# The first feed-forward block of a fused two-block kernel: gate and up products with the weights stationary and the tokens moving

## What was changed

For feed-forward 0 alone, the gate and up products swap their operands: a 128x128 block of the weights is stationary and the 256 tokens move. A block of rows then takes 4 blocks of hidden columns times 3 matmuls of 256 columns, in place of 2 halves of tokens times 3 matmuls of 512. Bank 0 of the pair gets the gate, bank 1 the up, each with two blocks of 128 hidden columns by 256 tokens; that is the layout that f_hi and f_lo have. The four transposes of each step go. ScalarE and VectorE make f_hi and f_lo from glu_a in SBUF instead of a PSUM bank. TensorE waits for VectorE's product of step j-1 before it writes the pair again in step j.

```diff
+TURNED = (0,)
@@ ScalarE, step of a feed-forward
                         for tt in range(TT):
+                            if f in TURNED:
+                                act.activation(glu_s[:, tt, :], glu_bank(f, jb, 0)[:, GC * tt:GC * tt + GC], ACT.Silu)\
+                                   .then_inc(sem("sg_ready"), 1)
+                                continue
                             act.activation(glu_s[:, tt, :], glu_bank(f, jb, tt)[:, 0:GC], ACT.Silu,
                                            scale=rstd[:, tt:tt + 1] if f else 1.0).then_inc(sem("sg_ready"), 1)
...
-                        act.activation(f_hi[:, jb % 2, :, :].rearrange("p a b -> p (a b)"), bank[6 + tg % 2][:, :],
-                                       ACT.Copy).then_inc(sem("hi_t"), 1)
+                        glu_t = glu_a[:, :, :].rearrange("p a b -> p (a b)") if f in TURNED else bank[6 + tg % 2][:, :]
+                        act.activation(f_hi[:, jb % 2, :, :].rearrange("p a b -> p (a b)"), glu_t, ACT.Copy).then_inc(sem("hi_t"), 1)
@@ VectorE, step of a feed-forward
                         next_lo(0)
+                        if f in TURNED and jb:
+                            last = item["tg"] + jb - 1
+                            dve.wait_ge(sem(f"t_free{last % 2}"), last // 2 + 1 + (0 if i is None else i))
                         for tt in range(TT):
                             dve.wait_ge(sem("sg_ready"), 2 * (item["gi"] + jb) + tt + 1 + two(2))
+                            if f in TURNED:
+                                ins = dve.tensor_tensor(glu_a[:, tt, :], glu_bank(f, jb, 1)[:, GC * tt:GC * tt + GC], glu_s[:, tt, :], ALU.mult)
+                                if tt:
+                                    ins.then_inc(sem("t_done"), 1)
+                                continue
...
-                        dve.tensor_tensor(f_lo[:, jb % 2, :, :].rearrange("p a b -> p (a b)"), bank[6 + tg % 2][:, :],
+                        glu_t = glu_a[:, :, :].rearrange("p a b -> p (a b)") if f in TURNED else bank[6 + tg % 2][:, :]
+                        dve.tensor_tensor(f_lo[:, jb % 2, :, :].rearrange("p a b -> p (a b)"), glu_t,
                                           f_hi[:, jb % 2, :, :].rearrange("p a b -> p (a b)").bitcast(F32), ALU.subtract)\
                            .then_inc(sem(f"t_free{tg % 2}"), 1)
@@ TensorE, glu_unit
                     wv = [r_[:, u % RING, 512 * kk:512 * kk + 512] for r_ in (w_hi, w_lo)]
-                    for tt in range(TT):
+                    for q in range(4) if turned else []:
+                        whi, wlo = [v[:, P * q:P * q + P] for v in wv]
+                        ins = three(bank[2 * pair + q // 2][:, T * (q % 2):T * (q % 2) + T], whi, wlo, h_hi[:, kt, :], h_lo[:, kt, :],
+                                    kt == 0 and q % 2 == 0, kt == KT - 1 and q % 2 == 1)
+                    for tt in [] if turned else range(TT):
                         ins = three(bank[2 * pair + tt][:, :], h_hi[:, kt, tt * P:(tt + 1) * P], h_lo[:, kt, tt * P:(tt + 1) * P],
                                     wv[0], wv[1], kt == 0, kt == KT - 1)
@@ TensorE, step of a feed-forward
-                        glu_unit(u, 0, None, two).then_inc(sem("unit_used"), 1)
-                        if jb == 1:
-                            glu_transposes(item["tg"], item["gi"])
-                        glu_unit(u + 1, 1, None, two).then_inc(sem("unit_used"), 1)
+                        if turned and jb > 1:
+                            pe.wait_ge(sem("t_done"), item["tg"] + jb + two(1))
+                        glu_unit(u, 0, None, two, turned=turned).then_inc(sem("unit_used"), 1)
+                        if jb == 1 and not turned:
+                            glu_transposes(item["tg"], item["ga"])
+                        glu_unit(u + 1, 1, None, two, turned=turned).then_inc(sem("unit_used"), 1)
...
-                            if jb == NJ - 1 and kk == 0:
-                                glu_transposes(item["tg"] + jb, item["gi"] + jb)
+                            if jb == NJ - 1 and kk == 0 and not turned:
+                                glu_transposes(item["tg"] + jb, item["ga"] + jb)
                         ins.then_inc(sem("unit_used"), 1)
-                        if jb < NJ - 1:
-                            glu_transposes(item["tg"] + jb, item["gi"] + jb, two, 0 if i is None else i)
+                        if jb < NJ - 1 and not turned:
+                            glu_transposes(item["tg"] + jb, item["ga"] + jb, two, 0 if i is None else i)
```

More of the change, by code:

```diff
@@ L132, in begin_glu @@
         units.extend([(stage, 0, 0), (stage, 0, 1)])
-        add("gu", unit=u, sub=0, pair=pair, frees=frees)
+        f = int(stage[1]) if stage[0] == "f" else None
+        add("gu", unit=u, sub=0, pair=pair, frees=frees, f=f)
         norm_rest(norm) if inside is None else plan.extend(inside)
-        add("gu", unit=u, sub=1, pair=pair)
+        add("gu", unit=u, sub=1, pair=pair, f=f)
     def lin_out(stage, then, inside=()):
@@ L448, in make_plan @@
             item["tg"], item["hl"], item["gi"] = number("tg", NJ), number("hl", NJ), number("gi", NJ)
+            item["ga"] = number("ga", 0 if item["f"] in TURNED else NJ)
             for u in range(item["have"], min(item["unit"] + 3 * NJ + RING, len(units))):
@@ L453, in make_plan @@
         if k == "gp" and item["half"]:
-            item["gi"] = number("gi")
+            item["gi"], item["ga"] = number("gi"), number("ga")
         if k == "gt":
-            item["tg"], item["gi"] = number("tg"), count["gi"] - 1
+            item["tg"], item["ga"] = number("tg"), count["ga"] - 1
         if k in ("gu", "ffn", "nsa"):
@@ L1708, in three, with glu_unit @@
                 return pe.matmul(dst, lo, whi, start=False, stop=stop)
-            def glu_unit(u, half_, need=None, two=lambda a: 0, kks=range(4), pair=0):
+            def glu_unit(u, half_, need=None, two=lambda a: 0, kks=range(4), pair=0, turned=False):
                 pe.wait_ge(sem("raw_done"), u + 1 + two(3))
@@ L2032, in _ @@
                         pe.wait_ge(sem("x_ready"), 4 * xu[2] - 4 + item["frees"])
-                    ins = glu_unit(item["unit"], 0, item["need"], kks=kks, pair=item["pair"])
+                    ins = glu_unit(item["unit"], 0, item["need"], kks=kks, pair=item["pair"], turned=item["f"] in TURNED)
                     if item["sub"]:
@@ L2046, in step @@
                         u = item["unit"] + (2 + 3 * (jb - 1) if jb else 0)
+                        turned = f in TURNED
                         if jb == 0:
-                            glu_unit(u + 1, 1, item["need"], pair=FIRST_PAIR[f]).then_inc(sem("unit_used"), 1)
+                            glu_unit(u + 1, 1, item["need"], pair=FIRST_PAIR[f], turned=turned).then_inc(sem("unit_used"), 1)
                             return
-                        glu_unit(u, 0, None, two).then_inc(sem("unit_used"), 1)
-                        if jb == 1:
-                            glu_transposes(item["tg"], item["gi"])
-                        glu_unit(u + 1, 1, None, two).then_inc(sem("unit_used"), 1)
+                        if turned and jb > 1:
+                            pe.wait_ge(sem("t_done"), item["tg"] + jb + two(1))
+                        glu_unit(u, 0, None, two, turned=turned).then_inc(sem("unit_used"), 1)
+                        if jb == 1 and not turned:
+                            glu_transposes(item["tg"], item["ga"])
+                        glu_unit(u + 1, 1, None, two, turned=turned).then_inc(sem("unit_used"), 1)
                         u += 2
```

## What the kernel has to compute

```python
h = rms_norm(x, g_ffn_norm[l]) * (1.0 + sc_f) + sh_f          # 256 x 1024, f32
g_ff, u_ff = jnp.split(h @ w_gate_up[l], 2, axis=-1)          # 1024 x 5632, two halves of 2816
x = x + gt_f * ((jax.nn.silu(g_ff) * u_ff) @ w_down[l])       # 2816 x 1024
```

## The kernel as it stood

| | before |
|---|---|
| median of 3 runs | 1544.74 us (1544.31 to 1545.29) |
| the profiled execution | 1545.78 us, span 1543.8 us |
| mean granted TensorE clock of the profiled execution | 0.977 |
| busy, share of the span | PE 95%, PEld 76%, DVE 55%, ACT 45% |
| in the first feed-forward, 400 to 430 us | PE 30.00 us busy, PEld 24.83, DVE 14.48, ACT 12.61, granted clock 1.00 |

### Profiler output for the unedited kernel

How to read it: one execution, slowest core, us unless ns; L and a number is a source line. 1 busy time by engine, 2 the same in 40 slices (tenths; PEclk the granted TensorE clock), 3 DMA queues, 4 the chain that set the end, 5 groups by cost and what they waited for, 6 DMA issues and landing times.

```text
span 1543.8 us, 17907 instructions
## 1 busy us (share of the span) xinstructions
PE 1464.9 (95%) x6886; PEld 1167.6 (76%) x6886; DVE 851.0 (55%) x1023; ACT 688.9 (45%) x866; POOL 35.5 (2%) x53
## 2 busy tenths in 40 slices
PE   6989988899999999999999999999999887999998
PEld 3747666588888888888888888778888764688887
DVE  2676755554446544456764445566445567555453
ACT  2435444344444544444454444654444475454432
POOL 0000100000000000000000000200000020000000
PEclk8999999999999999999999999999999898999999
DMA  9853845556554655546555555555555430255562
GB/s 334 285 178 109 270 139 180 174 164 191 184 194 141 216 185 196 182 145 218 173 181 191 190 184 170 145 189 191 189 181 175 142 109 1 67 198 180 183 192 80
DMA packets 187879, 270.09 MB, mean 175 GB/s; under 512 B 8350, under 2 KB 134118, under 8 KB 187816
## 3 DMA queue, kind: packets, MB, share of 16 engines
q1 hardware_dynamic: 186448, 267.01, 52.6%
q10 hardware_dynamic: 1208, 1.94, 0.3%
q0 software_dynamic: 160, 0.26, 0.2%
HBM read 268.15 MB, written 1.05 MB: 174 GB/s over the span
## 4 chain that ended last, share of the span: by engine, by line
PE 85%; DVE 6%; ACT 4%; issue 2%; DMA 2%; SPq 1%; POOL 0%; ACTq 0%; DVEq 0%
PE bank L1706 25%; PE bank L1708 25%; PE bank L1707 25%; DVE w_lo_ring L1240 2%; PE bank L1736 2%; ACT w_hi_ring L912 1%; PE bank L1838 1%; PE bank L1867 1%; DMA arena<-in_w_mod_dram 1%; PE bank L2022 1%; PE bank L1925 1%; DMA raw_ring<-in_w_out_dram 1%; DMA raw_ring<-in_w_in_dram 1%; SPq L816 0%; DVE arena L1576 0%
## 5 line engine op out<-in xcount | busy, mean ns | idle before, releaser
L1240 DVE TENSOR_TENSOR w_lo_ring<-raw_ring,w_hi_ring 128x2048 fp32r<-128x2048 f32 x231 | 525.1, 2277 | 427.8 <-ACT w_hi_ring L1192 329.6
L1706 PE MATMUL bank<-w_hi_ring,h_hi 128*128 128x512 f32 x1360 | 548.3, 403 | 8.5 <-DVE w_lo_ring L1240 3.6
L1708 PE MATMUL bank<-w_hi_ring,h_lo 128*128 128x512 f32 x1360 | 535.4, 394 | 0.0
L1707 PE MATMUL bank<-w_lo_ring,h_hi 128*128 128x512 f32 x1360 | 535.2, 394 | 0.0
L1192 ACT ACTIVATE w_hi_ring<-raw_ring 128x2048 fp32r<-128x2048 f32 x158 | 302.6, 1915 | 295.5 <-PE bank L1708 292.2
L1706 PEld LDWEIGHTS bank<-w_hi_ring,h_hi 128*128 128x128 f32 x1360 | 258.8, 190 | 78.9 <-issue 23.7
L1708 PEld LDWEIGHTS bank<-w_hi_ring,h_lo 128*128 128x128 f32 x1360 | 258.4, 190 | 56.2
L1707 PEld LDWEIGHTS bank<-w_lo_ring,h_hi 128*128 128x128 f32 x1360 | 258.9, 190 | 50.3
L1706 PE MATMUL bank<-w_hi_ring,f_hi 128*128 128x512 f32 (+1 forms) x456 | 177.7, 390 | 0.0
L1708 PE MATMUL bank<-w_hi_ring,f_lo 128*128 128x512 f32 (+1 forms) x456 | 176.7, 388 | 0.0
L1707 PE MATMUL bank<-w_lo_ring,f_hi 128*128 128x512 f32 (+1 forms) x456 | 176.5, 387 | 0.0
(11 more groups left out here) (250 smaller groups left out, 849.0 us busy)
## 6 DMA issues: line engine op xcount, KB each, us to landing
raw_ring<-in_ffn_w_gate_up_dram SPq DMA_DIRECT2D x176, 512.0 KB
raw_ring<-in_ffn_w_down_dram SPq DMA_DIRECT2D x44, 1024.0 KB
raw_ring<-in_w_in_dram SPq DMA_DIRECT2D x22, 1024.0 KB
raw_ring<-in_w_gate_up_dram SPq DMA_DIRECT2D x44, 512.0 KB
arena<-in_w_mod_dram SPq DMA_DIRECT2D x12, 1024.0 KB, 7.9
raw_ring<-in_w_mod_dram SPq DMA_DIRECT2D x12, 1024.0 KB
raw_ring<-in_w_down_dram SPq DMA_DIRECT2D x11, 1024.0 KB
raw_ring<-in_conv_w_in_dram SPq DMA_DIRECT2D x16, 512.0 KB
```

Source lines behind the costliest of these rows:

```text
L1240: dve.tensor_tensor(w_lo[:, u % RING, 0:words], raw[:, r % RING, 0:words], w_hi[:, u % RING, 0:words].bitcast(F32), ALU.subtract).then_inc ...
L1706: pe.matmul(dst, hi, whi, start=start, stop=False)
L1707: pe.matmul(dst, hi, wlo, start=False, stop=False)
L1708: return pe.matmul(dst, lo, whi, start=False, stop=stop)
```

## Timing with the edit

Change in run time: +0.24%.

| | before | after |
|---|---|---|
| median of 20 runs | 1544.48 us (1540.95 to 1547.10) | 1547.35 us (1544.55 to 1551.87) |
| ratio of after to before | | 1.0024, 95% interval 1.0016 to 1.0032 |
| the profiled execution | span 1543.8 us, clock 0.977 | span 1544.9 us, clock 0.976 |
| first feed-forward, from its first gate matmul to the next stage's | 305.89 to 495.84 = 189.95 us | 306.48 to 498.88 = 192.40 us |

The change made the kernel slower by 2.9 us as the difference of the medians; the ratio stands for 3.7 us, with 2.5 to 4.9 by its interval. The spans of single executions differ by more than that, so the place of the loss is read from the stage and not from the span.

A forecast was written before the change was run, and what follows sets the result against it. The prediction took TensorE to bound the first feed-forward: products +4.4 us and transposes -4.9 us sum to -0.5 us, new waits nothing. It forecast 1544.5 us, no measurable change, with a range of 1542.0 to 1558.0 us.

The forecast's parts named there:

- two terms: First feed-forward, on TensorE: gate and up products 4.4 us more, eleven groups of transposes 4.9 us less.
- The new waits: First feed-forward: silu and product end within about 1.5 us, behind a down product of 5.4 us; cost nothing.
- the pace of a 256-column matmul: Gate and up products of the first feed-forward: 0.1175 us a start, 124.1 us for 1056 against 119.7 before.
- the forecast -0.5: First feed-forward: the sum of +4.4 us for the products and -4.9 us for the transposes.
- f_hi and f_lo would be ready earlier: Down products of the first feed-forward: unchanged, with their operands ready earlier; no time counted for it.
- The rival that was written down: Gate and up products: load and matmul overlap imperfectly, 0.13 us a start, 17.6 us more, 1557.4 us; chance of slower 0.35.
- the forecast of no change: Whole kernel: 1544.5 us, no measurable change; chance of staying within 0.2% 0.56.

## Review

### Why the prediction was wrong

**What decided the outcome.** Each step traded four transposes for a costlier form of the gate and up products. Without the transposes and with the products as before, a step of the feed-forward took 16.32 us, against 16.80 with them; with the turned products and no transposes it took 16.98. So the transposes gave back 0.48 us a step and the turned products cost 0.66 (0.64 in their own starts, the rest in longer first starts of the down product behind them), net +0.18 us a step and +2.0 us in eleven. This is the main cause of the 2.9 us by which the kernel became slower, and it repeats: with all five feed-forwards turned the kernel was 8.8 us slower (ratio 1.0063, interval 1.0046 to 1.0080).

**Right: what bounds the stage, and which two terms make the sum.** The prediction said that TensorE sets the pace there and only what it issues counts: products that cost more against transposes that go. After the change TensorE still had no gap in the steady steps. Leaving the transposes out of all five feed-forwards made the kernel 25.2 us faster (ratio 0.9843, interval 0.9827 to 0.9860), 5.0 us a feed-forward, so nearly all of them lay on TensorE's path. The new waits cost nothing in the steady steps, as forecast. This is the timeline of the kernel after where the next step could have waited:

```profile
418.29 0.66 ACT L1204 ACTIVATE glu_s<-bank 128x256 f32<-128x256 f32 x2 [3.85 <-PE bank L1724]
418.70 0.76 DVE L1667 TENSOR_TENSOR glu_a<-bank,glu_s 128x256 f32<-128x256 f32 x2 [1.94 <-ACT glu_s L1204]
```

Silu starts 0.2 us after the down product has begun at 418.09, and VectorE's product is done at 419.46; the down product lasts 5.5 us, so both are long done when TensorE comes back to the pair.

**Wrong: the pace of a 256-column matmul.** The prediction priced the turned gate and up products at 4.4 us more than before. It took 0.1175 us a start from a place where the stationary block has 60 columns, checked that loads of 128 columns can follow each other every 0.11 us, and concluded that the load fits behind the matmul at no cost. In the changed kernel a start took 0.1200 us. That is 2.5 ns more on 1056 starts, or 2.6 us of the 3.4 us between the forecast -0.5 and the measured +2.9. The width of the stationary block was shown to matter: with 64 columns in place of 128 throughout the same stage the pace was 0.1133, with 96 it was 0.1158. At 0.1200 the products of the feed-forward cost 7.0 us more than before, and not 4.4.

The kernel before held two hints of the right number. Around 1244 us it has pairs of bf16 matmuls with 128 stationary and 256 moving columns, which start 0.12 us apart at full clock. And its 512-column starts take 0.2267 us with 128 stationary columns, where 512 columns at 2.4 GHz are 0.2133: 0.0134 is added to each start, and on 256 columns at 2.4 GHz (0.1067) the same addition gives 0.1201. That the second working fits holds for 128 columns only. With 64 stationary columns the addition was 0.0163 at 512 moving columns (0.2296) but 0.0066 at 256 (0.1133), so it would have missed there.

The Trainium skill, page "TensorE: Matmul & The Clock Gate", section "LDWEIGHTS (loading the stationary operand)", gives a load as columns / 1.2 ns, which makes an estimate of 107 ns for 128 columns. The slope agrees here, the length does not: at full clock loads of 32, 64, 96 and 128 columns were recorded at 108, 134, 161 and 190 ns, about 0.85 ns a column on top of a constant of some 80 ns, and such records overlap each other. The Trainium skill, same page, section "Back-to-back issue gap", says that the spacing in a stream of loads and matmuls "is set by *both* ops"; the trace agrees in part: at 256 moving columns 64, 96 and 128 stationary columns gave 113, 116 and 120 ns, while at 512 moving columns 64 and 96 were no faster than 128.

**Smaller misses.** The transposes were worth 5.3 us in eleven steady steps and not 4.9: the starts behind each group ran at about 0.232 us for a while before they came back to 0.2267, and this went with them. Part of it was lost again at the end of the feed-forward, which the prediction had at nothing when it said that f_hi and f_lo would be ready earlier. Before, the last group of transposes stood between two down products; now one follows the other at once, and TensorE waits for VectorE's f_lo of the last step:

```profile
490.91 0.68 DVE L1678 TENSOR_TENSOR f_lo<-glu_a,f_hi 128x512 fp32r<-128x512 f32 x1
491.25 0.39 PE L1724 MATMUL bank<-w_hi_ring,f_lo 128*128 128x512 f32 x1
491.75 0.47 PE L1722 MATMUL bank<-w_hi_ring,f_hi 128*128 128x512 f32 x1
```

The two starts are 0.50 us apart in place of 0.23, a pause of 0.27 us.

At the entry the first 24 turned matmuls, at the low granted clock, took 5.25 us, as long as the 12 that they replace. The eight transposes of the norm behind them took 1.22 us after and 0.87 before, because the granted clock rose later against them (0.64 on average over them after, 0.91 before). Nothing shows that the change brought this 0.35 us: in the kernel with all five feed-forwards turned they took 0.80 us, at a granted clock of 1.00.

The stage's measured +2.45 us is thus about +2.0 from eleven steps, less 0.16 because 24 of the 1056 starts ran at the low clock and cost no more there, +0.27 for the pause and +0.35 for the transposes of the norm. These figures come from one trace of each kernel. The remaining 0.4 us to the 2.9 of the medians is not located; it is less than the width of the interval.

**The rival that was written down** comes nearest to what happened: load and matmul do not overlap perfectly, with 0.13 us a start and 1557.4 us. Its direction was right and its size was not, 0.1200 against 0.13. The smallest extra was enough, since the two terms nearly cancel. The time of 1547.35 us lies in the stated range of 1542.0 to 1558.0 us; the forecast of no change missed the sign, which hung on 2.5 ns. The forecast of 1544.5 us also lies 0.3 us above its own sum, which gives 1544.74 - 0.5 = 1544.2.

**Open.** Why 128 columns give 0.1200 is not settled. Among 64, 96 and 128 columns the pace grows with the width, but over all widths seen with 256 moving columns it does not: 32 columns had 0.1177 us, 48 had 0.1133, 60 had 0.1175, 64 had 0.1133, 96 had 0.1158 and 128 had 0.1200. The values for 32, 48 and 60 are from stretches of a dozen to two dozen starts and may hold a slower beginning; the others held through the whole stage. With 96 columns the single distances alternate between 0.113, 0.117 and 0.120. So that the load is the longer of the two at 128 columns is a reading and not shown; the runs do not show at which point of a load the next matmul is let go.

### What to carry to other kernels

When an operand swap halves the moving width, the number of starts doubles, and so does what each start costs beyond its columns; take the pace from a row, or from a small kernel, that has both the same moving and the same stationary width. An addition read at another moving width need not carry over: with 128 stationary columns it was 13 ns at 512 and at 256 moving columns, with 64 it was 16 ns and 7 ns. Ask also what the work that goes was covering: here a wait of 0.27 us for VectorE lay behind the last group of transposes. A swap that saves transposes by halving the moving width wins only if the transposes are worth more than the doubled addition: here 0.48 us against 0.66 us a step. Where two terms cancel within a few tenths of a per cent, an error of 2 ns in the pace decides the sign, and leaving out each term in a kernel of its own shows it.

### What the runs showed of the hardware

At the low granted clock the addition is gone. The first gate and up matmuls run at a granted clock of 0.50, which is 1.2 GHz. The kernel before there:

```profile
306.88 0.63 PE L1708 MATMUL bank<-w_hi_ring,h_lo 128*128 128x512 f32 x1
...
310.72 0.63 PE L1708 MATMUL bank<-w_hi_ring,h_lo 128*128 128x512 f32 x1
```

and the kernel after:

```profile
307.04 0.41 PE L1724 MATMUL bank<-h_hi,w_lo_ring 128*128 128x256 f32 x1
...
311.52 0.41 PE L1724 MATMUL bank<-h_hi,w_lo_ring 128*128 128x256 f32 x1
```

9 starts in 3.84 us are 0.4267 us each, and 21 in 4.48 us are 0.2133: 512 and 256 columns at 1.2 GHz with nothing added, so at this clock both forms cost the same. At full clock 512 columns had 0.2267 and 256 had 0.1200, each 13 ns above its columns.

With 512 moving columns a narrower stationary block brought nothing: 0.2296 us at 64, 0.2300 at 96, against 0.2278 on average at 128 in the changed kernel and 0.2267 where no start of another form stands between them.

The recorded length of a load follows the clock too. For 64, 96 and 128 columns it was 134, 161 and 190 ns at full clock and 223, 281 and 330 ns at the low one: about 0.87 ns and 1.67 ns a column.
